# Projections of a hybrid decoder layer: place of the logarithms on ScalarE, gate loads and buffers, waits of the output projection

## The diff under test

The scalings of the HGRN2 gates are written as three operations over all heads. The logarithms of both recurrences stand two units later in ScalarE's order. `gsb` has three buffers. The loads of gates 0 and 1 are issued at the slot of `br01`, ahead of the store of the last gate panel; each load waits for the stores of its own parity up to its own, and the load of gate b is issued at the slot of branch panel b + 1. Each of the output projection's first eight units waits for the turned rows that it reads, and the fourth part of `merged` is turned at unit UO + 2.

```diff
-    gsb = at("gsb", [P, 2, TT * 512], OV + 16 * K)
-    prod = at("prod", [P, TT * 512], OV + 24 * K)
+    gsb = at("gsb", [P, 3, TT * 512], OV + 16 * K)
+    prod = at("prod", [P, TT * 512], OV + 28 * K)
...
-        if u == UO:
-            pe.wait_ge(S("m_hi"), KT)
-            pe.wait_ge(S("m_lo"), KT)
+        if UO <= u < UO + KT // 2:
+            pe.wait_ge(S("m_hi"), kt + 2)
+            pe.wait_ge(S("m_lo"), kt + 2)
...
     def hg_dve1(dve, link):
-        for h in range(4):
-            link(dve.tensor_scalar(hgk[:, h, :], hgk[:, h, :], lb[:, 3, h:h + 1], None, ALU.mult))
-            link(dve.tensor_scalar(hgb[:, h, :], hgb[:, h, :], lb[:, 3, h:h + 1], lb[:, 2, h:h + 1], ALU.mult, ALU.add))
+        lb3, lb2 = (lb[:, q, :].unsqueeze(2).to_broadcast([P, 4, T]) for q in (3, 2))
+        link(dve.tensor_tensor(hgb[:], hgb[:], lb3, ALU.mult))
+        link(dve.tensor_tensor(hgb[:], hgb[:], lb2, ALU.add))
+        link(dve.tensor_tensor(hgk[:], hgk[:], lb3, ALU.mult))
...
-    put("act", HG0 + 3, hg_act3)
+    put("act", HG0 + 5, hg_act3)
...
-    put("act", G + 3, gl_act1)
+    put("act", G + 5, gl_act1)
...
     for c in range(4):
-        pos = min(UO - 4 + 2 * c, UO)
+        pos = UO - 4 + 2 * c
...
     def gate_load(sp, b):
-        sp.wait_ge(S("gates_out0"), 16 * 6)
-        sp.wait_ge(S("gates_out1"), 16 * 6)
-        if b >= 2:
-            sp.wait_ge(S("gate_used"), b - 1)
+        sp.wait_ge(S(f"gates_out{b % 2}"), 16 * (b // 2 + 1))
+        if b >= 3:
+            sp.wait_ge(S("gate_used"), b - 2)
         else:
             sp.wait_ge(S("branch_lo"), 24)
             sp.wait_ge(S("branch_hi"), 24)
-        sp.dma_start(gsb[:, b % 2, :], gates_d[b]).then_inc(S(f"gate_in{b % 2}"), 16)
+        sp.dma_start(gsb[:, b % 3, :], gates_d[b]).then_inc(S(f"gate_in{b % 3}"), 16)
...
+            if key == "br01":
+                gate_load(sp, 0)
+                gate_load(sp, 1)
             old = panels[pi - 2]["key"] if pi >= 2 and s_ == len(panels[pi]["src"]) - 1 else ""
...
             if key.startswith("br"):
                 b = int(key[2]) * 4 + int(key[3])
-                if b >= 2:
-                    gate_load(sp, b - 2)
+                if b >= 3:
+                    gate_load(sp, b - 1)
...
             if k_ == len(slots) - 8:
-                gate_load(sp, 10)
                 gate_load(sp, 11)
```

More of the change, by code:

```diff
@@ L190, in build_program @@
     merged = at("merged", [P, TT, D], OV)
-    gsb = at("gsb", [P, 2, TT * 512], OV + 16 * K)
-    prod = at("prod", [P, TT * 512], OV + 24 * K)
+    gsb = at("gsb", [P, 3, TT * 512], OV + 16 * K)
+    prod = at("prod", [P, TT * 512], OV + 28 * K)
+    assert STG >= OV + 32 * K
     h2 = at("h2", [P, TT, D], HR_AT + 16 * K)
@@ L514, in dve_read_panel @@
             m = merged[:, :, c * 512:(c + 1) * 512]
-            g3 = gsb[:, b % 2, :].rearrange("p (a b) -> p a b", a=TT)
+            g3 = gsb[:, b % 3, :].rearrange("p (a b) -> p a b", a=TT)
             s3 = src[:].rearrange("p (a b) -> p a b", a=TT)
@@ L1551, in _ @@
                 b = (u - UB - 3) // 2
-                act.wait_ge(S(f"gate_in{b % 2}"), 16 * (b // 2 + 1))
-                act.activation(gsb[:, b % 2, :], gsb[:, b % 2, :], ACT.Sigmoid).then_inc(S("gate_sig"), 1)
+                act.wait_ge(S(f"gate_in{b % 3}"), 16 * (b // 3 + 1))
+                act.activation(gsb[:, b % 3, :], gsb[:, b % 3, :], ACT.Sigmoid).then_inc(S("gate_sig"), 1)
         r_sq_act(act, 3)
```

## The computation

```python
def hgrn2_mixer(p, lower_bound, norm_gain):
    ...
    f = lb + (1.0 - lb) * jax.nn.sigmoid(z)
    log_f = jnp.log(jnp.maximum(f, TINY))
    k = (1.0 - lb) * jax.nn.sigmoid(-z)
    o = gated_linear_recurrence(q, k, i, log_f)
    ...
def gla_mixer(p, w_a2, b_a, norm_gain):
    ...
    log_a = to_heads(jax.nn.log_sigmoid(a) / GLA_TAU, GLA_HEADS)
    ...
    p = split_cols(h @ w_in)
    branches = jnp.stack([o_a, o_b, o_c])
    proj = jnp.einsum('nbtw,nwd->nbtd', branches, w_branch)
    gates = jax.nn.sigmoid(p["merge_gate"].reshape(B, T, 3, D)).transpose(2, 0, 1, 3)
    merged = jnp.sum(gates * proj, axis=0)
    return (merged @ w_out).astype(h.dtype)
```

## Where the time went without the edit

| | before |
|---|---|
| median of three runs | 1761.16 us (1760.99 to 1764.04) |
| the profiled execution's own time | 1762.93 us |
| its span in the profile | 1761.0 us |
| TensorE busy in the span | 1565.1 us (89%) |
| GpSimd busy | 617.9 us, all of it before the experts |
| ScalarE, VectorE busy | 576.3 us, 614.2 us |
| DMA | 549.59 MB, mean 312 GB/s |
| mean granted TensorE clock | 0.943 |

### Its profile

One profiled execution on the slowest core, in us unless ns is written; L12 is line 12 of the kernel. 1 busy time (PEld: TensorE's weight loads), 2 busy tenths in 40 slices (PEclk: granted clock), 3 DMA queues, 4 the chain that ended last, 5 costly groups with the idle time before them and its releaser, 6 DMA issues.

```text
span 1761.0 us, 27301 instructions
## 1 busy us (share of the span) xinstructions
PE 1565.1 (89%) x10756; PEld 945.8 (54%) x10756; DVE 614.2 (35%) x1093; ACT 576.3 (33%) x945; POOL 617.9 (35%) x482
## 2 busy tenths in 40 slices
PE   6999999989999988995988888988898889798887
PEld 6998888878877777882333233333233323233322
DVE  2461334346657525014323232322232323232323
ACT  5453454453454455443221212121212121212121
POOL 4796886677887878880000000000000000000000
PEclk9999999999999999997999898999898989998989
DMA  7853555444545488854999999999999999999996
GB/s 271 234 210 122 185 173 181 147 153 145 179 160 176 118 263 321 276 210 152 399 429 428 429 428 428 429 429 428 429 428 429 428 429 428 428 428 429 428 428 267
DMA packets 110871, 549.59 MB, mean 312 GB/s; under 512 B 19620, under 2 KB 21976, under 8 KB 85592
## 3 DMA queue, kind: packets, MB, share of 16 engines
q1 hardware_dynamic: 110552, 548.69, 78.7%
q10 hardware_dynamic: 256, 0.03, 0.0%
HBM read 540.28 MB, written 8.39 MB: 312 GB/s over the span
## 4 chain that ended last, share of the span: by engine, by line
PE 53%; DMA 34%; DVE 6%; ACT 2%; issue 2%; POOL 2%; SPq 1%; DVEq 0%; ACTq 0%
DMA ring<-in_w_down 31%; PE pj L462 21%; PE pj L1681 10%; PE px L1641 8%; PE pj L469 6%; POOL wr L426 2%; DMA gsb<-gates_d 2%; PE px L1164 1%; PE px L1658 1%; SPq L1452 1%; PE px L958 1%; DVE st L1178 1%; PE px L888 1%; DMA ring<-in_w_in 1%; DVE rr L706 1%
## 5 line engine op out<-in xcount | busy, mean ns | idle before, releaser
L426 POOL TENSOR_TENSOR wr<-ring,wr 128x512 fp32r<-128x512 f32 (+1 forms) x472 | 614.1, 1327 | 173.7 <-ACT wr L421 167.8
L462 PE MATMUL pj<-wr,hr 128*128 128x512 f32 x1920 | 456.1, 395 | 9.4 <-ACT wr L421 6.8
L462 PEld LDWEIGHTS pj<-wr,hr 128*128 128x128 f32 x1920 | 358.5, 189 | 88.0 <-ACT wr L421 7.3
L421 ACT ACTIVATE wr<-ring 128x512 fp32r<-128x512 f32 (+1 forms) x480 | 285.1, 616 | 246.4 <-PE pj L462 167.2
L1681 PE MATMUL pj<-ring,act_t 128*32 128x512 f32 x1024 | 208.3, 750 | 105.7 <-DVE ohwt L1823 47.1
L1829 DVE TENSOR_TENSOR x_sb<-x_sb,px 128x512 f32<-128x512 f32 x256 | 176.0, 688 | 335.8 <-PE px L1641 335.8
L1641 PE MATMUL px<-yt,ohwt 128*128 128x512 f32 x512 | 264.4, 645 | 0.0
L1658 PE MATMUL px<-ring,xt 128*32 128x256 f32 x4032 | 241.0, 391 | 16.4 <-DMA ring<-in_w_gate_up 15.5
L1658 PEld LDWEIGHTS px<-ring,xt 128*32 128x32 f32 x4032 | 130.2, 108 | 134.4 <-DMA ring<-in_w_gate_up 27.7
L1641 PEld LDWEIGHTS px<-yt,ohwt 128*128 128x128 f32 x512 | 90.4, 202 | 195.5 <-issue 103.2
L1576 ACT ACTIVATE yt<-pj 128x512 f32<-128x512 f32 x128 | 76.4, 597 | 361.5 <-PE pj L1681 361.5
(11 more groups left out here) (325 smaller groups left out, 881.8 us busy)
## 6 DMA issues: line engine op xcount, KB each, us to landing
ring<-in_w_gate_up SPq DMA_DIRECT2D x126, 2048.0 KB, 22.0
ring<-in_w_down SPq DMA_DIRECT2D x64, 2048.0 KB, 15.2
ring<-in_w_in SPq DMA_DIRECT2D x44, 2048.0 KB, 8.1
ring<-in_w_out SPq DMA_DIRECT2D x8, 2048.0 KB, 10.0
ring<-in_w_branch SPq DMA_DIRECT2D x8, 1024.0 KB, 6.2
gsb<-gates_d SPq DMA_DIRECT2D x12, 512.0 KB, 6.8
ring<-in_w_branch SPq DMA_DIRECT2D x8, 512.0 KB, 6.8
ahead<-in_w_gate_up SPq DMA_DIRECT2D x2, 2048.0 KB, 7.6
```

What stands on the lines that cost most here:

```text
L421: act.activation(half(hi), src, ACT.Copy).then_inc(S("split_hi"), 1)
L426: e.tensor_tensor(half(lo), src, half(hi).bitcast(F32), ALU.subtract).then_inc(S(done), 1)
L462: mm = pe.matmul(bank[:, tt * 512:(tt + 1) * 512], a_(ah, tt), wu[wh], start=first and n == 0, stop=last and n == 2)
```

## Measured

The edit saved 1.0% of the run time.

| | before | after |
|---|---|---|
| median, same chip, 5 runs each | 1760.99 us (1759.87 to 1764.04) | 1742.84 us (1742.03 to 1750.57) |
| ratio after / before | | 0.9896, 95% interval 0.9877 to 0.9915 |
| span of the profiled execution | 1761.0 us | 1743.3 us (its own time 1745.15) |
| ratio of what was forecast | | 1739 / 1761 = 0.9875 |

The kernel is 18.2 us faster; 1739 was forecast, with 1731 to 1750 as the range.

What follows compares the result with a forecast made beforehand. TensorE was taken as the limit, busy except in three holes; 5.6 + 1.8 + 14.0 + 2.6 + 3.7 = 27.7 us was the upper bound, about 22 kept. Prediction: 1739 us, range 1731 to 1750.

Steps and rivals of the forecast that it cites:

- TensorE is the limit: Where the change acts: TensorE is busy nearly without a break except in three holes; no TensorE work is added.
- a gain ahead of the routing reaches the end whole: Expert stage: it starts by the router's result, so a gain there should reach the end whole.
- The branch stage: Branch projections and output projection: TensorE waits 14.0 us, GLA hole included; clock costs 2.6 us and at most 3.7 us.
- the early gates would share the DMA engines with the branch weights: Branch projections: early gate loads share the DMA engines with the weights, a reason for keeping about 22 us; no size given.
- The HGRN2 logarithms: Around 360 to 380 us: moved two units back, ScalarE keeps splitting weights; 5.6 us idle and about 1.8 us clock.
- GpSimd's lack of slack: GpSimd, 15.0 us busy of 15 in one such stretch, will still be slowed by VectorE's scans and gate products.
- The wider VectorE form: HGRN2 gate scalings on VectorE: the wider form replaces eight steps by three; no size of its own.
- The GLA logarithms: GLA recurrence, 515 to 530 us: repeats the HGRN2 hole smaller, 1.9 us idle; its hole is among the 14.0 us.
- The way to the other side: Later logarithms delay the recurrences' first scores, or early gates hold back weight slots: about 1766 us; slower 0.02.
- upper bound of 27.7: All stages together: 5.6 + 1.8 + 14.0 + 2.6 + 3.7 = 27.7 us, of which about 22 was kept.

Runs made afterwards that it cites:

- the gates' part undone: Changed kernel with two gate buffers, first gate loaded only after the last gate panel's store, gate b at branch panel b + 2's slot: 1751.53 us, ratio 0.9928.
- the output projection's part undone: Changed kernel whose output projection's first unit waits for all sixteen turned and split rows, the fourth turn standing before it: 1749.34 us, ratio 0.9934.

## Review

### Why the prediction was right, and which terms were mis-sized

**Main cause.** The change gained 18.2 us, and 15.1 us of it lie in the branch projections and the start of the output projection, where TensorE had two holes and ran at a lower granted clock behind each. The first hole closed because gates 0 and 1 are loaded as soon as the branches are finished (asked for at 607.5 us, not at 621.0 behind the store of the last gate panel). With only these two loads put back late, the stretch from the turn of the GLA output to the first turn of the merged rows took 72.4 us, as before the change, against 67.1: 5.3 us. The second hole closed because the output projection begins on the rows that are turned, with the last sum and turn under its matmuls. With only that put back, the stretch from there to the router's first turn took 52.1 us against 44.4: 7.7 us. The kernel before took 54.2 there, 9.8 us more than the kernel after. The 2.1 us between 9.8 and 7.7 need both parts undone: with only the gates' part undone the stretch stayed at 44.4 us, so gates that come late cost something there only while the first unit waits for all rows. 5.3 + 9.8 = 15.1 us.

**What bounds the kernel.** The prediction said that TensorE is the limit, with holes, and that a gain ahead of the routing reaches the end whole. That held: 18.2 us at the router's first turn, 17.7 us in the spans. The experts behind it start when the routing is done and move with it.

**The branch stage.** Waits of 5.9 + 4.2 + 1.7 = 11.8 us and clock of 2.6 + 3.7 = 6.3 us, 18.1 us at most, were to be had; 15.1 us came. The granted clock is 1.00 in both places, where it was 0.71 and 0.74. A wait of 1.98 us took part of the rest: ScalarE now waits 4.71 us for a branch weight panel. The prediction had said that the early gates would share the DMA engines with the branch weights, without a price; that is not what happened. The two early gates were carried by 612 us, the DMA engines then stood idle until 615 us, and the weights were asked for at 615.4 us, behind the store of the last gate panel in the same queue, which had waited 6.7 us for VectorE to finish that gate panel. In the kernel before the weights were asked for behind that store as well (618.5 us); the wait for the late gate hid it. Whether they could have been asked for sooner, no run here shows.

**The HGRN2 logarithms.** The prediction had the gain that ScalarE, no longer behind the logarithms, keeps splitting weights. Here is the term that was mis-sized most: 5.6 us of idle and 1.8 us of clock, 7.4 us, were in the sum, and 3.2 us came, from the last attention product to the first HGRN2 scores (3.6 us when only the two places of the logarithms were put back). The reasoning on ScalarE held: its logarithm waits 0.30 us instead of 4.78. But TensorE is still idle 2.87 us from 360 to 380 us, with waits for GpSimd's halves (0.64 us) and for ScalarE's (1.40 us) among it. GpSimd is slow there: six halves take 10.72 us, 1.79 us each, beside VectorE's steps. Whether that makes the rest of the hole is open, as the next sentences show. The prediction named GpSimd's lack of slack and kept 5.7 us of its 27.7 back for all stages together; this stretch alone gave 4.2 us less than its term. Taking one sigmoid out of ScalarE's way, so that GpSimd started 0.95 us sooner, gained nothing: the halves took 1.90 us each and the stretch 33.7 us against 33.3.

**The wider VectorE form.** The prediction counted it as a help. It is worth at most 0.3 us in the trace of the kernel with the eight small steps back. The three wide steps themselves were quicker, 4.7 us where the eight took 6.9, but with GpSimd now kept busy the three steps behind them took 1.65 to 1.67 us each, not 0.69 to 0.70, and the whole chain up to the logarithm took 9.8 us against 9.0 before.

**The GLA logarithms.** 2.2 us were in the sum (8.1 - 5.9), 1.0 us came. In the profiled execution one negation on VectorE was held up for 6.32 us:

```profile
505.04 6.32 DVE L1057 TENSOR_SCALAR wbuf<-wbuf 128x512 f32<-128x512 f32 x1
```

It took 2.93 us before. In three other executions with the logarithms late and without such a long step the stretch was 23.0 to 23.1 us, 3.6 us less than before. With the logarithms' two places put back and a negation of only 0.44 us it took 26.1 us, so the place is worth about 3 us here: more than the term, hidden in this execution by the long step.

**The way to the other side**, later logarithms that delay the recurrences' scores, did not come: the first scores of both recurrences start earlier, by 2.1 and 2.9 us. Nor did early gates hold back weights: their transfers were over three microseconds before the next panel was asked for.

**The size.** 22 us were forecast out of an upper bound of 27.7, and 18.2 came. Against their terms the HGRN2 stretch gave 4.2 us less, the branch and output projections 3.0 us less and the GLA stretch 1.2 us less, and 1.0 us was lost ahead of all that was changed. Together the terms gave 8.4 us less than their bound, where 5.7 us had been allowed for. That allowance was a judgement and not a sum, and the size was met within the range for that reason, partly by luck.

**What is uncertain.** The five timed runs of the changed kernel reach from 1742.0 to 1750.6 us, those of the kernel before from 1759.9 to 1764.0. By their times alone the experiments are hardly apart from the changed kernel: its ratio to the kernel before is 0.9877 to 0.9915, with the gates' part undone it is 0.9899 to 0.9957, with only the first two gates late 0.9896 to 0.9947, with the output projection's part undone 0.9910 to 0.9957. Only with the logarithms' places undone, 0.9917 to 0.9966, do the intervals not meet. So the shares given here rest on one traced execution of each kernel. What speaks for them is that untouched stretches repeat: 44.4 us for the last in six kernels, 66.8 to 67.3 us for the one before it in the three that have early gates and no long addition, 33.3 us for the HGRN2 one in four. Long VectorE instructions, 7 to 14 us in the branch stage, stand in four of the eight profiled executions, and in one of these, the kernel with the first two gates late, another one of 12.60 us stands near 97 us, where it takes 1.38 us in the kernel after:

```profile
97.13 12.60 DVE L683 TENSOR_TENSOR sq<-pn 128x1024 f32<-128x1024 f32 x1
...
110.70 3.78 PE L692 MATMUL px<-sq,ca 128*128 128x512 f32 x4 [5.85 <-DVE sq L685]
```

That execution was 8.8 us behind the kernel after at the last attention product, in code that is the same in both, and it was the slowest of its kernel, 1758.59 us against a median of 1748.44. That such instructions make the spread of the times is likely by their price, which reaches from nothing to 8.8 us, and was not tested.

### What to carry to other kernels

A hole of TensorE costs more than its wait, here by nearly half as much again by the clock behind it (2.6 us on 5.9, and 2.2 us on 4.7), so read the granted clock of the stretch behind a hole before pricing it. Look also at what stands in front of a load in its queue: here weights were asked for behind a store that waited 6.7 us, and the DMA engines were idle for the last 3 of them. A load that waits for the last of many stores, and a matmul that waits for the last of many operands, are worth splitting to what each needs. Where GpSimd works without a pause, count VectorE's instructions with two SBUF operands (and, as the negation of 6.32 us shows, some with one) at what they take beside it, not at their shortest, and look at several executions before a difference of a few microseconds is put down to an edit.

### What the runs showed of the hardware

- A VectorE instruction can be held up by GpSimd for many of GpSimd's instructions in a row. The addition `merged<-merged,prod` took 1.22 us at its shortest and 7.33, 8.77, 10.24 and 14.05 us in four executions. In the last, GpSimd ran 14 subtractions of 1.25 us each without a pause, and the addition ended 1.09 us after their end. The other three, and the square `sq<-pn` of 12.60 us, each ended 1.08 us after the end of a GpSimd subtraction. The Trainium skill, in the page "SBUF — State Buffer", section "SBUF: two separate sides", says that a VectorE instruction with two SBUF inputs and a GpSimd instruction that reads SBUF exclude each other, and that whichever starts first holds the shared ports for its whole length. The trace agrees that they exclude each other; the 14.05 us, with GpSimd instructions of 1.25 us, show that the one that is held up need not get its turn after one of them. Why it does in some executions and not in others, no run here shows.
- It works the other way too: GpSimd's halves took 1.79 and 1.90 us each beside VectorE's HGRN2 steps, and 1.25 us each while the addition was held up.
- The granted clock followed TensorE's idle time. It is 1.00 in the stretches of the kernel after with holes of at most 2.0 us, and matmuls behind the pair of waits of 2.77 and 1.91 us took 279 ns each instead of 239.
